# Hybrid recurrent and attention layer on 8 cores: the last two channel blocks by halves, a ring of 17, whole first transfers

## Chip, cores and metric

The kernel runs on all 8 cores of one Trainium2 chip, each on its own data, with no exchange between them. The metric is the device time in microseconds (us) of the slowest core.

## What is computed

One decoder layer on x (1, 512, 2048), float32, to float32 precision:

```
proj = x @ w_in                      # 2048 x 10752; split into q, k, v, g_attn, x_rnn, g_rnn, m_attn, m_rnn
attn = sliding_window_attention(q, k, v, sinks, rel_bias)      # 16 heads, 4 key heads, window 128
y_attn = (attn * silu(g_attn)) @ w_attn_out
xb = causal_depthwise_conv(x_rnn)    # width 4
r, i = sigmoid(xb @ w_r + b_r), sigmoid(xb @ w_i + b_i)        # 16 blocks of 128 channels
a = exp(-8 r softplus(-lam));  u = sqrt(1 - a*a) * i * xb
h = scan(h = a * h_before + u)       # over positions
y_rnn = (h * silu(g_rnn)) @ w_rnn_out
mixed = sigmoid(m_attn) * y_attn + sigmoid(m_rnn) * y_rnn
out = layer_norm(alpha * x + mixed @ w_out) * ln_g + ln_b
```

## The kernel before

Each core makes 64 of the 512 output rows. For these it needs keys and values of 192 rows, and for the recurrence x_rnn and the gates of all rows up to its own (the host shifts x so that they end at column 512). So each core reads all weights: 256 units of 128 x 1024 float32 (512 KB), some 134 MB, and it multiplies x_rnn for 512 positions.

**Transfers.** SyncE issues the units in the order of the list STREAM, each into a slot of a ring `raw` of RING = 16 slots (`raw_more` adds 16 slots in the place of `xt`, the transposed x, once the last channel block has used it). Slots are planned in Python (SLOT, BEFORE_IT, from `free_after`): before each issue `slot_free` waits until the unit that had the slot is used or split. SyncE is in order, so a wait holds up everything behind it. `gate_units` (128 KB per block) and some small tensors go through the same queue. Own units carry the weights of the products for the core's own 64 rows, groups q, ga, gr, ma, at, mr, rn, out; `own_unit` (L933) multiplies one, four instructions on two halves of the array.

**TensorE's order** is STEPS: eight steps A (`recurrence_part`, channel blocks 0 and 1, x arriving), eight steps K (`previous_keys`, `own_keys`), then blocks t = 2 to 15 with four steps each: (t, 0) and (t, 2) are the two halves (k 0 to 7, 8 to 15) of x_rnn's product, 24 instructions each (L903 to L905: high x high, high x low part of x, low part of the weights x high), with the gates of block t - 1 (`recurrent_gates`, L951 to L953) at the end of (t, 0); (t, 1) and (t, 3) each hold a batch of own units (BATCH), 5 or 6 of them. Which units come in which batch follows from BEFORE, a list of 160 entries, ten of them among the keys and 150 over 26 batches. 12 units of rn are HELD back: five for (15, 3), one for T0, the rest for the tail (TAIL, steps T0 to T7), with the last rn units and all 32 units of `out`. The tail also holds gates 15, the residual (`residual`, L930) and two transposes of `mixed`.

**ACT and DVE** split x and the weights of x_rnn and of the keys into a high and a low part (`x_high`/`x_low`, `wx_high`/`wx_low`, `kv_high`/`kv_low`). For each block ACT starts the convolution (L444), DVE adds three taps (L622), both split it again, TensorE makes the gates, and ACT and DVE make sigmoid, exp, tanh, root, scan and `h_own` (L463 to L480, L636 to L660). `rec` and `drive` have NR = 2 buffers. `group_sigmoid` (L489) reads finished groups out of the two banks `own_bank`; a group that starts waits (`bank_read`) until its bank is read. The rn unit k waits for `own_kept` of block k.

**Start.** The first x unit and two first weight units come in six pieces, of 128 to 384 KB, with rows of 1 to 3 KB per partition (L358, L361), and ACT and DVE split each piece. Seven warm-up products of zeros, 64 x 64, run before (L1007). **End.** After the last own unit: statistics, two small products (L1108, L1109), normalization, store.

```
for item in STREAM:
    free.sort(key=lambda f: f[:2])
    _, slot, before = free.pop(0)
```

Of the kernel before, what the change touches and what calls it, by code (L numbers as in the profile page):

```python
# [12 lines left out]
P = 128  # L13
# [20 lines left out]
RING = 16  # L34
# [25 lines left out]
BATCHES = [("K", j) for j in range(1, XU, 2)] + [(t, j) for t in range(2, KT - 1) for j in (1, 3)]  # L60
# [54 lines left out]
READ_AT = {g: next_step(STEP_OF[g]) for g in GROUPS if g[0] in ("q", "at")}  # L115

def wx_number(t, h):


    return t + 5 if t < 2 else 2 * t + h + 3  # L120
# [7 lines left out]
def free_after(item):  # L128

    kind, a, b = item  # L130
    if kind == "x":
        return DONE["first", a, 0] - 0.5
    if kind == "kv":
        return DONE["keys", a, 0]
    if kind == "wx" and a < 2:
        return DONE["first", (XU // 2 - 1) * b, 0] - 0.4
    if kind == "wx":
        return (DONE["rec", a, 0] if b else DONE["rec", a - 1, 1] if a > 2 else DONE["keys", XU - 1, 0]) - 0.3
# [6 lines left out]
free += [(DONE["rec", KT - 1, k // HK], RING + k, ("rec", KT - 1, k // HK)) for k in range(KT)]  # L145
# [16 lines left out]
def hybrid_layer(nc, x_units, kv_units, wx_units, own_units, gate_units, lasting, passing, one_hot,  # L162
                 ln, out):
    with ExitStack() as ctx:
# [28 lines left out]
        NR = 2  # L193
# [19 lines left out]
        ident = lasting_sb[:, 0:3 * P].rearrange("p (a n) -> p a n", a=3)  # L213
        chan_sb = lasting_sb[:, 3 * P:3 * P + 8 * KT].rearrange("p (t n) -> p t n", n=8)
        keep_sb = lasting_sb[:, 3 * P + 8 * KT:LASTING]
        scales = sb("scales", [P, 3, KT])
# [26 lines left out]
        warm = g_rnn_t[:, :, :].rearrange("p k n -> p (k n)")  # L243
        WARM_UP = 7
# [15 lines left out]
        kv_used = sem("kv_used")  # L260
        bank_read = [sem("bank_read0"), sem("bank_read1")]
        zeros_ready = sem("zeros_ready")
# [944 lines left out]
```

## Time and profile before

| | us |
|---|---|
| median of 3 runs | 448.41 (447.3 to 475.05) |
| profiled execution, its own time | 448.3 |
| its span, slowest core (core 1) | 446.5 |
| spans of the other cores | 443.7 to 445.6 |
| PE busy, PE weight loads, DVE, ACT, POOL | 429.2, 241.3, 195.1, 210.9, 7.2 |
| granted clock of the cores | 0.994 to 0.996 |
| moved by the transfers | 139.73 MB, mean 313 GB/s |

All times inside the execution count from the start of its span. PE is TensorE's matmuls, PEld its weight loads, DVE is VectorE, ACT ScalarE, POOL GpSimd, SPq SyncE as it issues transfers. A time "to landing" goes from the issue of a transfer to its last part. Matmuls overlap in the profile, so the work of a run of them is read from the starts.

### The profile page before, as it was taken

The page shows a single profiled execution, that of the slowest core. Times are in us where ns is not written, and L with a number is a line of the kernel's source. Part 1 is how long each engine was busy: PE and PEld are TensorE (multiplying, and loading weights), DVE is VectorE, ACT ScalarE, POOL GpSimd, SP SyncE. Part 2 cuts the span into 40 slices and gives each one's busy share as a digit, 9 for nine tenths or more (in the row PEclk, how much of TensorE's full clock was granted, in tenths as well). Part 3 has the DMA queues.
Part 4 walks back from the last instruction along what each step waited for, and adds up shares of the span by engine and source line. Part 5 has one row for each costly group of instructions (what it writes and reads, how often), then busy time and mean ns, then how long its engine had stood idle before and what let it go on. Part 6 is the DMA issues. An engine that isn't in the chain of part 4 may idle for free.

```text
span 446.5 us, 5029 instructions; the slowest of 8 cores (443.7 to 446.5 us)
## 1 busy us (share of the span) xinstructions
PE 429.2 (96%) x1920; PEld 241.3 (54%) x1920; DVE 195.1 (44%) x300; ACT 210.9 (47%) x277; POOL 7.2 (2%) x17
## 2 busy tenths in 40 slices
PE   8899999999999999999999999999999999998983
PEld 4674546565555555565656555655555555643321
DVE  3656644546726351534444342625252525443003
ACT  4534159644655554635364544455455555671000
POOL 0000030000000001000000000000000000000000
PEclk9999999999999999999999999999999999999997
DMA  7999999999999999999999999999999999999991
GB/s 225 314 322 342 326 294 307 330 345 335 318 320 348 336 310 300 342 327 343 338 305 322 325 328 295 309 306 321 313 316 304 310 331 317 338 344 327 326 305 54
DMA packets 41043, 139.73 MB, mean 313 GB/s; under 512 B 4683, under 2 KB 7276, under 8 KB 41020
## 3 DMA queue, kind: packets, MB, share of 16 engines
q1 hardware_dynamic: 40220, 137.27, 94.6%
q0 software_dynamic: 800, 2.15, 1.9%
q8 instruction: 15, 0.25, 0.3%
q14 instruction: 8, 0.07, 0.0%
HBM read 138.56 MB, written 0.84 MB: 312 GB/s over the span
## 4 chain that ended last, share of the span: by engine, by line
PE 80%; DMA 12%; DVE 3%; ACT 2%; SPq 2%; issue 1%; DVEq 0%
PE own_bank L940 30%; PE xr_bank L903 13%; PE xr_bank L904 11%; PE xr_bank L905 11%; PE misc L940 5%; DMA raw<-kv_units 4%; DMA raw<-own_units 4%; DMA raw<-x_units 3%; PE gate_bank L951 2%; PE gate_bank L953 2%; PE gate_bank L952 2%; SPq L371 1%; PE own_bank L921 1%; PE misc L980 1%; DVE kv_lo L609 1%
## 5 line engine op out<-in xcount | busy, mean ns | idle before, releaser
L940 PE MATMUL own_bank<-raw,x_own 128*64 128x512 f32 x512 | 115.4, 596 | 0.0
L903 PE MATMUL xr_bank<-xt,wx_hi 128*128 128x512 f32 x240 | 97.6, 407 | 2.3 <-DVE xt L604 2.3
L904 PE MATMUL xr_bank<-xt,wx_hi 128*128 128x512 f32 x240 | 94.2, 392 | 0.0
L905 PE MATMUL xr_bank<-xt,wx_lo 128*128 128x512 f32 x240 | 93.8, 391 | 0.0
L940 PEld LDWEIGHTS own_bank<-raw,x_own 128*64 128x64 f32 x512 | 34.8, 137 | 67.0 <-issue 66.6
L903 PEld LDWEIGHTS xr_bank<-xt,wx_hi 128*128 128x128 f32 x240 | 45.2, 188 | 33.6 <-issue 21.3
L622 DVE SCALAR_TENSOR_TENSOR xc<-xr_bank,lasting_sb,xc 128x511 f32<-128x511 f32 (+2 forms) x48 | 35.9, 748 | 46.2 <-ACT xc L444 45.0
L614 DVE TENSOR_TENSOR wx_lo<-raw,wx_hi 128x1024 fp32r<-128x1024 f32 x29 | 35.4, 1222 | 46.0 <-ACT wx_hi L436 45.9
L905 PEld LDWEIGHTS xr_bank<-xt,wx_lo 128*128 128x128 f32 x240 | 45.2, 188 | 10.0
L904 PEld LDWEIGHTS xr_bank<-xt,wx_hi 128*128 128x128 f32 x240 | 45.3, 189 | 8.5
L463 ACT ACTIVATE rec<-gate_bank,lasting_sb 128x512 f32<-128x512 f32 x16 | 11.0, 688 | 81.2 <-PE gate_bank L953 81.2
L636 DVE TENSOR_TENSOR drive<-drive,xc 128x512 f32<-128x512 f32 x16 | 11.1, 693 | 72.3 <-ACT drive L464 72.3
L444 ACT ACTIVATE xc<-xr_bank,lasting_sb 128x512 f32<-128x512 f32 x16 | 12.4, 774 | 61.9 <-PE xr_bank L905 61.9
L436 ACT ACTIVATE wx_hi<-raw 128x1024 fp32r<-128x1024 f32 x29 | 30.2, 1043 | 1.8 <-DMA raw<-wx_units 1.8
L940 PE MATMUL misc<-raw,h_own 128*64 128x512 f32 x128 | 28.9, 596 | 1.8 <-DVE h_own L660 1.8
L463 ACT ACT_TABLE_LOAD x16 | 20.5, 1283 | 0.3
L472 ACT ACT_TABLE_LOAD x16 | 20.5, 1283 | 0.3
L480 ACT ACT_TABLE_LOAD x16 | 20.5, 1283 | 0.3
L653 DVE TENSOR_TENSOR_SCAN norm<-rec,drive 128x512 f32<-128x512 f32 x16 | 19.6, 1225 | 1.7
L940 PEld LDWEIGHTS misc<-raw,h_own 128*64 128x64 f32 x128 | 8.7, 137 | 18.8 <-issue 16.1
L428 ACT ACTIVATE kv_hi<-raw 128x1024 fp32r<-128x1024 f32 x8 | 8.4, 1055 | 19.0 <-DMA raw<-kv_units 13.9
L940 PE MATMUL own_bank<-raw,mixed_t 128*64 128x512 f32 x64 | 15.0, 598 | 2.2 <-DMA raw<-own_units 2.0
(148 smaller groups left out, 411.3 us busy)
## 6 DMA issues: line engine op xcount, KB each, us to landing
raw<-own_units SPq DMA_DIRECT2D x192, 512.0 KB, 13.1
raw<-wx_units SPq DMA_DIRECT2D x30, 512.0 KB, 12.6
raw_more<-own_units SPq DMA_DIRECT2D x16, 512.0 KB, 15.0
raw<-kv_units SPq DMA_DIRECT2D x8, 512.0 KB, 17.7
raw<-x_units SPq DMA_DIRECT2D x7, 512.0 KB, 13.8
gate_raw<-gate_units SPq DMA_DIRECT2D x16, 128.0 KB, 15.4
ln_gb<-ln POOLq DMA_DIRECT2D x4, 256.0 KB, 10.4
raw<-wx_units SPq DMA_DIRECT2D x2, 384.0 KB, 6.9
```

Of the source, the lines that this page charges most:

```text
L436: A(split_of(t)[0][:, h, :], raw_of(("wx", t, h)), ACT.Copy).then_inc(wx_hi_ready, 1)
L444: A(xc[:, t % 2, :], xr_bank[:, t % 2, :], ACT.Identity, scale=chan_sb[:, t, 3:4], bias=chan_sb[:, t, 4:5]).then_inc(conv_begun, 1)
L463: A(rec[:, t % NR, :], gate_bank[:, 0, :], ACT.Sigmoid, bias=chan_sb[:, t, 5:6]).then_inc(sig_r_ready, 1)
L472: A(decay_sq[:, :], rec[:, t % NR, :], ACT.Exp, scale=scales[:, 2, t:t + 1]).then_inc(decay_sq_ready, 1)
L480: A(norm[:, :], norm[:, :], ACT.Sqrt).then_inc(norm_ready, 1)
L614: V.tensor_tensor(lo[:, h, :], raw_of(("wx", t, h)), hi[:, h, :], ALU.subtract).then_inc(wx_lo_ready, 1)
L622: V.scalar_tensor_tensor(xc[:, t % 2, back:S], xr_bank[:, t % 2, 0:S - back], chan_sb[:, t, 3 - back:4 - back], xc[:, t % 2, back:S], ALU. ...
L653: V.tensor_tensor_scan(norm[:, :], rec[:, t % NR, :], drive[:, t % NR, :], 0.0, ALU.mult, ALU.add).then_inc(scan_done, 1)
L903: mm(bank, hi, xt[:, k, 0, :], start=(k == 0), stop=False)
L904: mm(bank, hi, xt[:, k, 1, :], start=False, stop=False)
L905: return mm(bank, lo, xt[:, k, 0, :], start=False, stop=(k == KT - 1))
L940: ins = mm(bank[rows], tokens[:, k, :], weights[:, CHUNK * n:CHUNK * n + CHUNK], start=(k == 0 and kind != "out"), stop=(k == last))
```

## The change

- RING = 17: one slot more. Room for it comes from NR = 1 (`rec` and `drive` single) and from `lasting`, of which only one identity and the constants are transferred now; the two half-sum matrices of the end are made by DVE (`half_constants`, in step (8, 2)).
- The first units are three whole 512 KB units `first` (x tile k and the weights of blocks 0 and 1 for two k in the first and the second, weights for four k in the third), packed by the host. `first_high` and `first_low` split them; DVE copies some high parts itself. The first x tile's products run in an order of their own (`recurrence_first`), high by high before a low part is there. The warm-up is five products of 128 x 128 ones. Key unit 1 is split in two pieces.
- The last two blocks: the steps are (14,0) (14,1) (15,0) (15,1) (14,2) (14,3) (15,2) (15,3). Batches of BEFORE are in (14,1) and (15,1), (14,3) is empty; gates 13 stay behind (14,0), gates 14 go to the start of (15,3), gates 15 stay in T0. ACT's and DVE's steps follow.
- BEFORE has 155 entries (145 over the 26 batches), HELD 17; T1 has 11 units instead of 5.
- The slots in `xt`'s place open one by one, after each k of block 15 (`prefix_used`), not by eights.
- The square of the decay is a product on DVE instead of a third exp on ACT; `gates_done` counts each of the two gates.
- `query_copy`: DVE copies the queries at the start of its step (2,2), ahead of `wx_low`.

Cut to its core:

```diff
-RING = 16
+RING = 17
...
-BEFORE += [(("rn", p), k) for p in range(2) for k in range(HK)]
-HELD = [(("rn", p), k) for p in range(2) for k in range(HK, KT - 2)]
-TAIL = {0: HELD[5:6], 1: HELD[6:-1], 2: [(("rn", 0), KT - 2), (("rn", 0), KT - 1)], 3: [HELD[-1], (("rn", 1), KT - 2)],
+BEFORE += [(("rn", p), k) for p in range(2) for k in range(HK - 5 * p)]
+HELD = [(("rn", p), k) for p in range(2) for k in range(HK - 5 * p, KT - 2)]
+TAIL = {0: HELD[5:6], 1: HELD[6:-1] + [(("rn", 0), KT - 2)], 2: [(("rn", 0), KT - 1)], 3: [HELD[-1], (("rn", 1), KT - 2)],
...
-BATCHES = [("K", j) for j in range(1, XU, 2)] + [(t, j) for t in range(2, KT - 1) for j in (1, 3)]
+BATCHES = [("K", j) for j in range(1, XU, 2)] + [(t, j) for t in range(2, KT - 2) for j in (1, 3)] + [(KT - 2, 1), (KT - 1, 1)]
...
-BATCH[KT - 1, 1] = []
+BATCH[KT - 2, 3] = []
 BATCH[KT - 1, 3] = HELD[:5]
-STEPS = [(c, u) for c in "AK" for u in range(XU)] + [(t, j) for t in range(2, KT) for j in range(4)] + [("T", i) for i in range(len(TAIL))]
+LAST_TWO = [(t, j + i) for j in (0, 2) for t in (KT - 2, KT - 1) for i in range(2)]
+REC_ORDER = [(t, h) for t in range(2, KT - 2) for h in range(2)] + [(t, j // 2) for t, j in LAST_TWO if j % 2 == 0]
+STEPS = [(c, u) for c in "AK" for u in range(XU)] + [(t, j) for t in range(2, KT - 2) for j in range(4)] + LAST_TWO + [("T", i) for i in range(len(TAIL))]
...
-        STREAM.append(("x", j, 0))
-        if j in (0, XU // 2 - 1):
-            STREAM += [("wx", t, int(j > 0)) for t in range(2)]
+        STREAM += [("first", 0, 0), ("first", 1, 0)] if j == 0 else [("x", j, 0)]
+        if j == 1:
+            STREAM.append(("first", 2, 0))
+        if j == XU // 2 - 1:
+            STREAM += [("wx", t, 1) for t in range(2)]
...
-            STREAM.append(("wx", c, 1) if j == 0 else ("wx", c + 1, 0))
+            STREAM.append(("wx", *REC_ORDER[REC_ORDER.index((c, j // 2)) + 1]))
...
-free += [(DONE["rec", KT - 1, k // HK], RING + k, ("rec", KT - 1, k // HK)) for k in range(KT)]
+free += [(DONE["rec", KT - 1, k // HK] - (HK - 1 - k % HK) / HK, RING + k, ("prefix", k, 0)) for k in range(KT)]
...
-        NR = 2
+        NR = 1
...
-        warm = g_rnn_t[:, :, :].rearrange("p k n -> p (k n)")
-        WARM_UP = 7
+        warm = sig_ma[:, 0, 0:SPAN]
+        WARM_UP = 5
...
+        def kv_pieces(u):
+            return [slice(0, CHUNK), slice(CHUNK, UNIT)] if u == 1 else [slice(0, UNIT)]
...
+                elif kind == "prefix":
+                    if a % HK < HK - 1:
+                        sp_eng.wait_ge(prefix_used, a - a // HK + 1)
+                    else:
+                        sp_eng.wait_ge(items_done, DONE["rec", KT - 1, a // HK])
...
-                    sp_eng.dma_start(lasting_sb[:, :], lasting).then_inc(lasting_landed, 16)
+                    sp_eng.dma_start(lasting_sb[:, 2 * P:LASTING], lasting).then_inc(lasting_landed, 16)
...
+            def first_high(u):
+                item = ("first", u, 0)
+                act.wait_ge(landed_sem(item), landed_count(item))
+                if u < 2:
+                    A(xt[:, u, 0, :], raw_of(item)[:, 0:S], ACT.Copy).then_inc(x_hi_ready, 1)
+                for t in (1,) if u < 2 else (0, 1):
+                    hi, lo, whole = first_weights(u, t)
+                    A(hi, whole, ACT.Copy).then_inc(wx_hi_ready, 1)
...
-                    act.wait_ge(items_done, DONE["rec", t - 1, h])
-                A(split_of(t)[0][:, h, :], raw_of(("wx", t, h)), ACT.Copy).then_inc(wx_hi_ready, 1)
+                    act.wait_ge(items_done, DONE["rec", *REC_ORDER[REC_ORDER.index((t, h)) - 2]])
+                A(split_of(t)[0][:, split_half(t, h), :], raw_of(("wx", t, h)), ACT.Copy).then_inc(wx_hi_ready, 1)
...
-                act.wait_ge(gates_done, t + 1)
+                act.wait_ge(gates_done, 2 * t + 1)
                 if t >= NR:
                     act.wait_ge(scan_done, t - NR + 1)
                 A(rec[:, t % NR, :], gate_bank[:, 0, :], ACT.Sigmoid, bias=chan_sb[:, t, 5:6]).then_inc(sig_r_ready, 1)
+                act.wait_ge(gates_done, 2 * t + 2)
...
-                    act.wait_ge(norm_sq_ready, t)
-                A(decay_sq[:, :], rec[:, t % NR, :], ACT.Exp, scale=scales[:, 2, t:t + 1]).then_inc(decay_sq_ready, 1)
-                if t >= 1:
...
+                elif step == (KT - 2, 3):
+                    convolution_begin(c)
+                    gate_high(c)
+                    convolved_high(c)
+                elif step == (KT - 1, 3):
+                    convolution_begin(c)
+                    gate_sigmoids(c - 1)
+                    gate_high(c)
+                    convolved_high(c)
+                    decays(c - 1)
+                    norm_root(c - 1)
...
+            def first_low(u):
+                item = ("first", u, 0)
+                hi, lo, whole = first_weights(u, 0)
+                if u < 2:
+                    dve.wait_ge(landed_sem(item), landed_count(item))
+                    V.tensor_copy(hi, whole).then_inc(first_hi_ready, 1)
+                    dve.wait_ge(first_hi_ready, u + 1)
+                else:
+                    dve.wait_ge(wx_hi_ready, 3)
+                V.tensor_tensor(lo, whole, hi, ALU.subtract).then_inc(wx_lo_ready, 1)
+                if u < 2:
+                    x_raw = raw_of(item)[:, 0:S]
+                    dve.wait_ge(x_hi_ready, u + 1)
+                    V.tensor_tensor(xt[:, u, 1, :], x_raw, xt[:, u, 0, :], ALU.subtract).then_inc(x_lo_ready, 1)
+                    V.tensor_copy(x_own[:, u, :], x_raw[:, S - OWN:S])
...
+                dve.wait_ge(decay_ready, t + 1)
+                V.tensor_tensor(decay_sq[:, :], rec[:, t % NR, :], rec[:, t % NR, :], ALU.mult).then_inc(decay_sq_ready, 1)
+                dve.wait_ge(tanh_ready, t + 1)
...
+            def query_copy():
+                dve.wait_ge(items_done, DONE["own", ("q", 0), KT - 1])
+                bank = bank_turn(("q", 0))[0]
+                V.tensor_copy(q_tok, own_bank[:, bank, :]).then_inc(bank_read[bank], 1)
...
+                elif step == (KT - 1, 3):
+                    convolution_taps(c)
+                    gate_input(c - 1)
+                    gate_low(c)
+                    convolved_low(c)
+                    norm_square(c - 1)
+                    recurrence(c - 1)
...
+            def recurrence_first(t):
+                hi, lo = (part[:, 0, 0:P] for part in split_of(t))
+                bank = xr_bank[:, t % 2, :]
+                if t == 0:
+                    pe.wait_ge(first_hi_ready, 1)
+                    pe.wait_ge(x_hi_ready, 1)
+                else:
+                    pe.wait_ge(wx_hi_ready, 1)
+                mm(bank, hi, xt[:, 0, 0, :], start=True, stop=False)
+                pe.wait_ge(wx_lo_ready, t + 1)
+                mm(bank, lo, xt[:, 0, 0, :], start=False, stop=False)
+                if t == 0:
+                    pe.wait_ge(x_lo_ready, 1)
+                mm(bank, hi, xt[:, 0, 1, :], start=False, stop=False)
...
+                mm(gate_bank[:, 0, 0:SPAN], warm[:, 0:P], warm, start=True, stop=True)
...
+                        if c == KT - 1 and k % HK < HK - 1:
+                            ins.then_inc(prefix_used, 1)
...
-                    if h == 0:
+                    if h == 0 and c < KT - 1:
...
+                if step == (KT - 1, 3):
+                    recurrent_gates(KT - 2)
```

## Rows read from the trace of the kernel before

**Rows 1.** The page: busy us by engine, then DMA's busy tenths in 40 slices.
```profile
PE 429.2 (96%) x1920; PEld 241.3 (54%) x1920; DVE 195.1 (44%) x300; ACT 210.9 (47%) x277; POOL 7.2 (2%) x17
DMA  7999999999999999999999999999999999999991
```
**Rows 2.** Waits of PE over the span: waiting line, releaser, us, times, longest.
```profile
PE xr_bank L903 <- DVE xt L604: 2.3, 3, 1.3
...
PE own_bank L940 <- DMA raw<-own_units: 2.0, 4, 1.4
...
PE misc L940 <- DVE h_own L660: 1.8, 1, 1.8
PE misc L912 <- DVE kv_lo L609: 1.1, 1, 1.1
...
PE own_bank L940 <- ACT sig_ma L494: 0.8, 1, 0.8
```
**Rows 3.** Waits of the DMA queue on SyncE: us, times, longest.
```profile
SPq L371 <- PE own_bank L940: 170.6, 126, 7.2
```
**Rows 4.** Stretches: length, busy us of PE, PEld, DVE, ACT, POOL, clock, DMA share, GB/s.
```profile
3.00:5.50 2.50, 2.50 (x8) 1.30 (x7) 0.79 (x2) 0.63 (x1) 0.00 (x0) 1.00 0.76 51
5.50:13.00 7.50, 6.99 (x19) 4.24 (x17) 4.09 (x8) 4.16 (x6) 0.00 (x0) 1.00 0.98 363
...
346.00:354.00 8.00, 8.00 (x37) 3.58 (x36) 5.61 (x10) 5.86 (x7) 0.00 (x0) 1.00 1.06 293
354.00:380.00 26.00, 26.00 (x115) 15.88 (x114) 9.98 (x14) 11.79 (x15) 0.00 (x0) 1.00 0.98 329
392.00:434.00 42.00, 38.59 (x202) 14.15 (x198) 9.02 (x14) 7.99 (x11) 0.00 (x0) 1.00 0.99 331
```
**Rows 5.** The chain that ended last, pieces of it: start, us, what.
```profile
27.04 20.06 DMA raw<-kv_units
...
53.26 1.14 DVE kv_lo L609
...
359.34 5.30 PE misc L940 x24
...
370.34 4.44 PE misc L940 x20
...
418.37 19.32 DMA raw<-own_units
437.83 1.09 PE own_bank L940 x4
```
**Rows 6.** Line L371 in the windows 360.3:360.5, 371.3:371.5 and 290:380: issues, time to landing.
```profile
L371 SPq DMA_DIRECT2D raw<-own_units x1: 327/327/327, 360.4 to 360.4; - x1
...
DMA to landing us min/median/max: 5.9/5.9/5.9
...
L371 SPq DMA_DIRECT2D raw<-own_units x1: 328/328/328, 371.4 to 371.4; - x1
...
DMA to landing us min/median/max: 8.1/8.1/8.1
...
DMA to landing us min/median/max: 5.6/8.5/12.3
```
**Rows 7.** Timeline, DVE, ACT and PE around two blocks: start, us, instruction, idle before.
```profile
352.31 1.23 DVE L653 TENSOR_TENSOR_SCAN norm<-rec,drive 128x512 f32<-128x512 f32 x1
...
359.38 0.69 ACT L463 ACTIVATE rec<-gate_bank,lasting_sb 128x512 f32<-128x512 f32 x1 [6.33 <-PE gate_bank L953]
...
394.09 1.97 PE L930 MATMUL own_bank<-lasting_sb,x_own 128*64 128x128 f32 x32
394.20 0.69 ACT L463 ACTIVATE rec<-gate_bank,lasting_sb 128x512 f32<-128x512 f32 x1 [1.81 <-PE gate_bank L953]
...
395.48 1.28 ACT L472
...
402.75 0.23 DVE L660 TENSOR_TENSOR h_own<-norm,g_rnn_t 128x64 f32<-128x64 f32 x1
```

More of the change, by code:

```diff
@@ L132, in free_after @@
         return DONE["first", a, 0] - 0.5
+    if kind == "first":
+        return DONE["first", a // 2, 0] - 0.6
     if kind == "kv":
@@ L159, in bank_turn, with hybrid_layer @@
     return n % 2, n // 2
-def hybrid_layer(nc, x_units, kv_units, wx_units, own_units, gate_units, lasting, passing, one_hot,
+def hybrid_layer(nc, first_units, x_units, kv_units, wx_units, own_units, gate_units, lasting, passing, one_hot,
                  ln, out):
@@ L336, in slot_free @@
                     sp_eng.wait_ge(x_lo_ready, x_number(UK * a + 1))
+                elif kind == "first":
+                    sp_eng.wait_ge(wx_lo_ready, 2 * a + 2)
                 elif kind == "wx":
@@ L347, in _ @@
                     src = x_units[a]
+                elif kind == "first":
+                    src = first_units[a]
                 elif kind == "kv":
@@ L427, in kv_high @@
                     act.wait_ge(kv_used, u - 1)
-                A(kv_hi[:, u % 2, :], raw_of(("kv", u, 0)), ACT.Copy).then_inc(kv_hi_ready, 1)
+                for cols in kv_pieces(u):
+                    A(kv_hi[:, u % 2, cols], raw_of(("kv", u, 0))[:, cols], ACT.Copy).then_inc(kv_hi_ready, 1)
             def wx_high(t, h):
@@ L547, in _ @@
                         norm_root(0)
+                elif step == (KT - 1, 1):
+                    norm_root(KT - 3)
                 elif j == 1 and c != "T":
@@ L763, in sum_stats @@
                 V.bn_stats(stats[:, p, :], own_bank[:, bank_turn(("out", p))[0], :]).then_inc(stats_ready, 1)
-            V.memset(warm, 0.0).then_inc(zeros_ready, 1)
+            V.memset(warm, 1.0).then_inc(warm_ready, 1)
             for step in STEPS:
@@ L769, in _ @@
                     if j == 0:
-                        for piece in range(2):
-                            x_low_first(piece)
-                            wx_low_first(piece, 0)
-                            wx_low_first(piece, 1)
+                        first_low(0)
+                        first_low(1)
                     else:
                         x_low(j)
+                    if j == 1:
+                        first_low(2)
                     if j == XU // 2 - 1:
@@ L806, in _ @@
                         recurrence(0)
+                elif step == (KT - 1, 1):
+                    recurrence(KT - 3)
                 elif j == 1 and c != "T":
@@ L850, in _ @@
                 for g in GROUPS:
-                    if READ_AT.get(g) == step and g[0] == "q":
-                        dve.wait_ge(items_done, DONE["own", g, KT - 1])
-                        V.tensor_copy(q_tok, own_bank[:, bank_turn(g)[0], :]).then_inc(bank_read[bank_turn(g)[0]], 1)
-                    if READ_AT.get(g) == step and g[0] == "at":
+                    if READ_AT.get(g) == step:
                         attention_branch(g[1])
@@ L900, in recurrence_part @@
                 at = P * (k % HK)
-                hi, lo = (part[:, h, at:at + P] for part in split_of(t))
+                hi, lo = (part[:, split_half(t, h), at:at + P] for part in split_of(t))
                 bank = xr_bank[:, t % 2, :]
@@ L1134, in bucket_one_hot @@
     return rows
-def half_constants():
-    import numpy as np
-    same = np.eye(P, dtype=np.float32)
-    other = np.roll(same, OWN, axis=0)
-    return np.ascontiguousarray(np.stack([same, 0.5 * same + 0.5 * other, 0.5 * same - 0.5 * other], axis=1))
 def kernel(x, w_in, conv_w, conv_b, w_r, b_r, w_i, b_i, lru_lambda, sinks, w_attn_out, w_rnn_out, w_out,
```

166 lines of the change are left out of this document (92 added, 74 removed).

## The prediction

> **What bounds the kernel now.** I read the page first. TensorE is busy 96% of the span and the 16 DMA engines show 9 tenths or more in every slice but the first and the last [rows 1], so two resources look full, and the question is which of them sets the end. The waits of PE answer for TensorE: outside the warm-up and the statistics at the end it waits 8.0 us in all, 2.3 at the start for split x tiles, 1.1 for split key weights, 0.8 for a sigmoid, 1.8 for the last `h_own`, 2.0 for units of the last product [rows 2]. The rest is work, and the change takes none of it away. The DMA queue's own waits answer for the transfers: SyncE stood 170.6 us in front of slots that PE had not freed [rows 3]. So over most of the span the ring, and behind it PE, holds the transfers back. In the tail that turns round: PE uses a unit (512 KB) in 0.88 us (24 instructions of L940 are 6 units, 5.30 us), but the chain of waits ends with one transfer issued at 418.37 that landed 19.32 us later, at 437.69, then PE at 437.83 for the last unit, and 8.8 us from that landing to the end of the span [rows 5]. With the queue full it moves 331 GB/s [rows 4], 0.524 MB every 1.58 us, nearly twice what PE needs.
>
> So the end is the last landing plus 8.8 us, and the last landing is set by how early the queue stops running short. I number the units as they stand in STREAM, from 0 to 255. The last unit of before that had to wait for the ring at the end of a gap is 218: issued at 371.4 (first of the batch (14,3)), landed 8.1 later, 379.5 [rows 6]. From there 37 units need (437.69 - 379.5)/37 = 1.573 us each. That is the rate I use behind the change.
>
> **The change, part by part.**
>
> *Start.* The same 1.5 MB go as three whole transfers instead of six pieces with rows of 1 to 3 KB. Between 3 and 5.5 us the queue moved only 51 GB/s, behind that 363 [rows 4]. If the small rows made that, up to (363 - 51) x 2.5 / 363 = 2.1 us come back; if it is the start of the engines themselves, nothing. I take 0.6. `lasting` is 256 columns shorter, 131 KB, 0.4 us at 331 GB/s, ahead of x unit 6. The softplus chain loses one operation of about 0.1 us. PE's own gains here (dense warm-up, smaller memset, first matmul before the low parts, key unit 1 split in two, 1.1 us [rows 2]) are hidden: the chain that releases PE at 54.4 is the landing of key unit 4 (issued 27.04, 20.06 us in flight), its split, the softplus operations on DVE and `kv_lo` at 53.26 [rows 5], and that moves only with the transfers. So PE is earlier by 0.6 + 0.4 + 0.1 = 1.1 us from there on (bounds 0.4 and 2.6). DVE's new chain in `first_low` (copies of weights) is longer by about an operation per unit; it is covered by the same landings, and costs under 1 us if they come early.
>
> *Queries copied first, half constants on DVE, squares of the decay on DVE instead of ACT.* DVE is busy 44% and PE has no wait on any of these [rows 1, 2]; nothing. The copy goes ahead of one `wx_low`, by 0.7 us or less.
>
> *NR = 1.* The sigmoid of a block now waits for the scan of the one before. In a steady block the scan starts at 352.31 and takes 1.23, the sigmoid starts at 359.38 [rows 7], so it has 5.8 us in hand; nothing.
>
> *Shares.* BEFORE has 145 entries for the 26 batches instead of 150, so groups end in other steps. Block at(1) started in step (10,1) behind one unit and waited 0.8 us for the sigmoid of ma(1) [rows 2]; now four units (3.5 us) stand ahead of it, and the wait goes: 0.8 us of PE.
>
> *Held units and turns by halves.* HELD grows from 12 to 17 entries by my count of the lists. The last `h_own` was ready 8.8 us after its sigmoid started (394.20, to 402.75 + 0.23) [rows 7]; one operation fewer on ACT makes it 8.4. Now block 14's chain runs in front of it and, with NR = 1, holds that sigmoid until scan 14. Counted from the end of the last half, with 0.6 to 0.7 for a pass over 512 columns and 1.28 for a table load [rows 7]: convolution 0.7, table 1.3, two sigmoids 1.3, two copies 1.0, table 1.3, tanh and exp 1.3, two products on DVE 1.4, root, product and scan 0.7 + 0.7 + 1.2 = 10.9. Block 15 is ready at 10.9 + 8.4 = 19.3. PE arrives there after gates (1.4), six units (5.3), gates (1.4), the residual (1.8, L930 [rows 7]) and 11 units (9.7): 19.6. So the 1.8 us go, with 0.3 in hand; what is missed by more comes back as a wait one for one, but for the reason that follows it costs the end nothing up to some 3 us. They sit ahead of a tail that waits for transfers, so they come out of PE's chain and go into waits for DMA.
>
> *Ring of 17 and early prefix slots.* What counts is when the queue stops running short. Slots of `xt` k = 0 to 7 open during (15,0), which now is the second of the last four halves and no longer the third, one every 0.7 us (a half takes from the end of the batch at 359.34 + 5.30 to the next batch at 370.34 [rows 5]) instead of eight at once at 370.34 + 4.44 + 5.7 = 380.5. Against that, five units fewer have been consumed at any step near the end. The last gap of the queue becomes that ahead of batch (14,1). Before, that batch starts at 359.34 [rows 5], and its first free slot is taken at 360.4 [rows 6], 1.05 later. After: 359.34, less 5 x 0.883 = 4.4 for the units not done, less 0.8 and 1.1 from above, is 353.0; plus 1.05 is 354.1. By the plan that slot goes to unit 207 (the first of the batch is unit 190, plus 17). It lands 5.9 later if like the one at 360.4, 8.1 if like that at 371.4 [rows 6]; I take 6.5, nearer the first, since it too ends a gap of a full block: 360.6. Then 48 units at 1.573 are 75.5: last landing 436.1, against 437.7.
>
> **Sum.** 436.1 + 8.8 = 444.9 us of span against 446.5, so -1.6. The profiled execution took 448.3 us with its span of 446.5, 1.8 around it, and lies 0.1 under the median of the runs shown. The forecast is 448.3 - 1.6 = 446.7 us. PE alone would be done earlier: 438.9 less 1.8, 2.0, 0.8 and 1.1 is 433.2, against 436.1 + 0.1 + 1.1 = 437.3 with the landings. So PE's wait for units in the tail should grow from 2.0 to about 4 us.
>
> At this point the trace and the Trainium skill part. The row of the tail shows 331 GB/s with a queue that is never short [rows 4]. The Trainium skill, page DMA: Bandwidth & Descriptors, section Specifications, puts the limit that two cores at one memory stack leave each of them at about 358 GB/s. By that a unit would take an estimated 1.46 us and the 48 units 70 us, and PE, not the transfers, would set the end. Behind the start the rows show 293 to 331, so I go by the row.
>
> **Rivals.**
>
> *PE sets the end.* If the queue keeps ahead (a higher rate with more in flight, or an earlier end of its last gap by 3 us and more), all of PE's gains show: 446.5 - 1.8 - 2.0 - 0.8 - 1.1 = 440.8, time 442.6. For it: 17 slots and eight early ones mean more in flight. Against it: in-flight transfers were many in the tail of before too, and it still moved 331.
>
> *The held units starve the queue (slower).* Five slots more stay shut while the queue is short. Before, in 346 to 354, it moved 293 GB/s, then 329 [rows 4]. Place: units 207 to 218, between 354 and 375. Price: landing of 207 after 8.5 us, the median of 290 to 380 [rows 6], instead of 6.5, and twelve units at 524 / 293 = 1.79 us instead of 1.57, 2.6 us: together 4.6 against a gain of 1.6, so 451.3. It decides above 1.6 us.
>
> *The start does nothing.* First transfers land no earlier, only the 0.4 and 0.1 remain: 447.3, within the likeliest.
>
> *One buffer too few.* If ACT or DVE run more than 5.8 us late in each block, sigmoid and scan lock, and each of 13 blocks costs PE time; at 1 us each 459. The hand of 5.8 us speaks against it.
>
> **How the numbers follow.** Transfers set the end, with the start doing something or nothing: 0.62, from 445 to 448.6 (landing of 207 after 5.9 or 8.1, start 0 or 2.1). PE sets the end: 0.15, about 442.6 to 444.5. Starved queue: 0.17, 449 to 451.3. Locked buffers or another wait in each block: 0.04, over 457. More than 2% faster would need over 9 us, more than all waits of PE together: 0.02. Two per cent, 9 us, is about what a measurement of this kernel can tell from no change. That gives 0.02 faster, 0.94 same, 0.04 slower. The range that leaves out 2 in 10 is 442.8 to 450.2.
>
> **What would show it.** (a) PE's wait for `h_own` gone, that for the sigmoid of `sig_ma` gone, that for `raw<-own_units` about 4 us; (b) PE at the end of the keys 1.1 us earlier; (c) batch (14,1) starting near 353 and the first issue behind it near 354; (d) the last landing near 436 and 8.8 us from it to the end. It is wrong if the tail shows no waits for units (then PE was the bound), if the rate behind 360 differs from 331 GB/s, or if a wait on scan or `h_own` appears.

## The result, and the profile after

Time after: 446.42 us median of 17 runs (445.41 to 447.91), beside 448.37 us of the kernel before in the same set. The medians differ by 2.0 us; the ratio, with its 95% interval, is 0.994 [0.992, 0.996], within the 2% called the same. A second set on another chip gave 445.80 against 447.61, 1.8 us less, 0.997 [0.996, 0.999]. Some executions took 466 us and more, because the cores of one die or both ran at a lower clock in them (in the third set of experiments most did of several kernels); they are left out of every median and ratio here, and only the cores of a die that was not disturbed are used from them. The forecast was 446.7 us.

The profiled execution took 446.65 us, 444.8 of them the span of core 7, the slowest. Two rows of its page, then the spans of all cores (the last two rows are the medians of the dies):

```profile
PE 428.5 (96%) x1916; PEld 242.2 (54%) x1916; DVE 207.0 (47%) x325; ACT 201.5 (45%) x262; POOL 7.2 (2%) x17
...
DMA  7999999999999999999999999989898999999992
```
```profile
core 0: 443.0 us, clock 0.995
core 1: 443.1 us, clock 0.990
core 2: 442.8 us, clock 0.993
core 3: 442.5 us, clock 0.997
core 4: 443.1 us, clock 0.995
core 5: 444.3 us, clock 0.991
core 6: 441.7 us, clock 0.995
core 7: 444.8 us, clock 0.988
die 0 (median of its cores): 442.9 us, clock 0.994
die 1 (median of its cores): 443.7 us, clock 0.993
```

As before both resources are full [rows 1]. New is that the slowest core has the lowest clock; that of the kernel before had 0.994. More on this below.

The waits of PE on core 7, to be laid beside [rows 2]:

```profile
PE xr_bank L990 <- DVE xt L654: 2.8, 3, 2.1
PE xr_bank L1003 <- ACT xt L443: 2.1, 1, 2.1
PE misc L1044 <- DVE h_own L714: 1.4, 1, 1.4
PE own_bank L1044 <- DMA raw_more<-own_units: 1.3, 4, 0.7
...
PE own_bank L1044 <- DMA raw<-own_units: 0.4, 2, 0.2
```

The waits for `kv_lo` and for the sigmoid of `sig_ma` are gone, the one for `h_own` is not (1.8 before, 1.4 now), and the start has a new one, 2.1 us in front of the first matmul of the layer. That matmul still starts earlier, at 7.19 instead of 8.15, since the warm-up ends earlier. The stretches of [rows 4] (length, busy us of PE, PEld, DVE, ACT, POOL, clock, DMA share, GB/s):

```profile
3.00:5.50 2.50, 2.08 (x7) 1.37 (x5) 0.00 (x0) 0.00 (x0) 0.00 (x0) 1.00 0.93 247
5.50:13.00 7.50, 5.62 (x16) 3.84 (x17) 5.27 (x13) 4.07 (x7) 0.00 (x0) 0.77 0.98 302
346.00:354.00 8.00, 8.00 (x36) 5.70 (x32) 4.05 (x7) 3.23 (x4) 0.00 (x0) 1.00 0.97 339
354.00:380.00 26.00, 26.00 (x115) 16.15 (x115) 10.19 (x15) 9.53 (x13) 0.00 (x0) 1.00 1.00 330
392.00:434.00 42.00, 39.30 (x182) 12.53 (x180) 7.77 (x13) 8.09 (x10) 0.00 (x0) 1.00 1.01 336
```

Between 3 and 5.5 us the queue moves 247 GB/s instead of 51, but from 5.5 to 13 it moves 302 instead of 363: over both stretches 2.9 MB in either kernel, on these two slowest cores. The clock of 0.77 from 5.5 to 13 stands behind the wait in front of the first matmul. From 354 on the queue moves 330 and 336, about the rate of before. The chain of waits ends as it did [rows 5]: the batch (14,1), then one long transfer, then PE.

```profile
354.07 5.30 PE misc L1044 x24
...
418.43 17.57 DMA raw<-own_units
436.12 1.09 PE own_bank L1044 x4
```

The last landing is at 436.00 and the span ends 8.8 us behind it (8.8 to 9.3 on the other cores). The first issue behind the start of batch (14,1), unit 207, to be laid beside [rows 6] (line L401 in the window 355.0:355.3):

```profile
L401 SPq DMA_DIRECT2D raw<-own_units x1: 328/328/328, 355.1 to 355.1; - x1
...
DMA to landing us min/median/max: 5.3/5.3/5.3
```

So unit 207 landed at 355.12 + 5.3 = 360.4, and the 48 units behind it took (436.0 - 360.4)/48 = 1.575 us each.

**What the other cores show.** In the other profiled cores the same steps lie earlier: batch (14,1) starts between 350.7 and 352.4, unit 207 lands at 356.4 to 358.7, the last unit at 432.9 to 435.4, 1.56 to 1.61 us per unit. PE uses unit (q, 15) at 75.1 to 75.6 on six of them, where the kernel before had 76.5 to 78.3. Core 7 alone has 78.44. Over all undisturbed cores of all executions the median span is 444.05 to 444.2 us before and 442.6 to 443.1 after, 1.0 to 1.5 us less, and the slowest core of an execution is 1.5 to 1.7 us over its median core in either kernel.

### The profile page after: what moved, and what is told of

It reads as the page before. It is cut to its first block, busy times and chain, and to the rows that moved or that the text cites. A ratio compares the mean times of both kernels' runs of the same rounds, so it can differ in the third digit from the quotient of the medians.

```text
span 444.8 us, 5031 instructions; the slowest of 8 cores (441.7 to 444.8 us)
## 1 busy us (share of the span) xinstructions
PE 428.5 (96%) x1916; PEld 242.2 (54%) x1916; DVE 207.0 (47%) x325; ACT 201.5 (45%) x262; POOL 7.2 (2%) x17
## 4 chain that ended last, share of the span: by engine, by line
PE 84%; DMA 7%; ACT 3%; DVE 3%; issue 1%; SPq 1%; DVEq 0%; ACTq 0%
PE own_bank L1044 32%; PE xr_bank L990 14%; PE xr_bank L991 12%; PE xr_bank L992 12%; DMA raw<-own_units 4%; DMA raw<-x_units 3%; PE misc L1044 3%; PE own_bank L1025 2%; PE gate_bank L1056 1%; PE gate_bank L1055 1%; PE gate_bank L1057 1%; SPq L401 1%; PE misc L1016 1%; PE misc L1018 1%; PE misc L1017 1%
## 5 line engine op out<-in xcount | busy, mean ns | idle before, releaser
L476 ACT ACTIVATE xc<-xr_bank,lasting_sb 128x512 f32<-128x512 f32 x16 | 12.4, 775 | 75.5 <-PE xr_bank L992 75.5
L1044 PE MATMUL misc<-raw,h_own 128*64 128x512 f32 x96 | 22.0, 596 | 0.0
L460 ACT ACTIVATE kv_hi<-raw 128x1024 fp32r<-128x1024 f32 (+1 forms) x9 | 8.5, 958 | 18.5 <-PE misc L1018 8.8
L1044 PE MATMUL own_bank<-raw_more,mixed_t 128*64 128x512 f32 x64 | 15.0, 598 | 1.3 <-DMA raw_more<-own_units 1.3
L660 DVE TENSOR_TENSOR kv_lo<-raw,kv_hi 128x1024 fp32r<-128x1024 f32 (+1 forms) x9 | 9.8, 1103 | 11.9 <-ACT kv_hi L460 11.8
```

The lines of the kernel that those rows point to most:

```text
L476: A(xc[:, t % 2, :], xr_bank[:, t % 2, :], ACT.Identity, scale=chan_sb[:, t, 3:4], bias=chan_sb[:, t, 4:5]).then_inc(conv_begun, 1)
L1044: ins = mm(bank[rows], tokens[:, k, :], weights[:, CHUNK * n:CHUNK * n + CHUNK], start=(k == 0 and kind != "out"), stop=(k == last))
```

## The experiments

Twelve kernels ran, four to a set, each set on a chip of its own with the kernel before beside it. I compare medians, ratios to the kernel before of the same set, and the median span of all undisturbed cores ("median core"). For that the changed kernel has 443.1 in the run of the result and 442.6 in the second set; it did not run in the first and the third, so differences to it are given as a range or hold to some 0.5 us. The kernel before has 444.2, 444.05 and 444.1 in the three sets. The edits are cut to the lines that matter.

### Do transfers set the end? Half the bytes, then half the work

Half the bytes of the last product (both matmuls of such a unit then read the half that was fetched):

```
-                sp_eng.dma_start(raw_of(item), src).then_inc(...)
+                if kind == "own" and a[0] == "out":
+                    sp_eng.dma_start(raw_of(item)[:, 0:CHUNK], src[:, 0:CHUNK]).then_inc(...)
```

> The changed kernel with each of the 32 units of the last product (w_out) fetched as half a unit, 256 KB, and both of its matmuls reading that half: the last product is computed with half of its weights, everything else is unchanged, and PE has the same instructions. Theory (transfers set the tail): the queue has 8.4 MB less to move, so the last landing is no longer late, PE's waits for raw_more (1.3 to 2.2 us on the cores of the changed kernel) go to 0, and the end moves by that much and no more: 446.4 - 1.7 = about 444.7 us (444.2 to 445.1). The wait for h_own (1.4) stays, for it has nothing to do with transfers. Rival (PE sets the end, the late units are noise of the profile): 446.4, no change. Rival (transfers were slowing PE's own work as well): below 443.5.

Measured: 442.04 us, 0.988 [0.986, 0.990]; median core 439.1, 3.5 to 4.0 less than the changed kernel, where 1.7 were expected. The waits of PE on its slowest core are those of the start, of the statistics, and this one:

```profile
PE misc L1047 <- DVE h_own L717: 1.3, 1, 1.3
```

No wait for `raw_more` is left: the last landing is at 409.2 to 410.9, some 20 us ahead of PE's last unit, so PE sets the end here. The gain is also below the 443.5 us of the second rival, in which transfers slow PE's own work. The starts of the units decide between that and a wait that the view of waits undercounts. In the changed kernel, core 7, the timeline of the last units (start, us, instruction, idle before) is:

```profile
430.54 1.08 PE L1044 MATMUL own_bank<-raw,mixed_t 128*64 128x512 f32 x4 [0.24 <-DMA raw<-own_units]
432.33 1.08 PE L1044 MATMUL own_bank<-raw_more,mixed_t 128*64 128x512 f32 x4 [0.71 <-DMA raw_more<-own_units]
433.62 1.08 PE L1044 MATMUL own_bank<-raw_more,mixed_t 128*64 128x512 f32 x4 [0.22 <-DMA raw_more<-own_units]
```

A unit that stands alone is drawn 1.08 us long, since the ends of matmuls are modelled; in a row of units that are all there, the next starts 0.86 us behind. By the starts PE lost 1.79 - 0.86 = 0.93 us at 432.33, where the view says 0.71. Summed from unit 240 on, PE lost 3.0 us on core 7 and 2.7 to 4.2 on the others, against 1.5 to 3.2 before. On core 0 PE took 35.6 us from the use of unit (rn 0, 15) to the last unit, less 4.0 lost is 31.6, and with half the bytes it took 31.57 on every core. So PE's own work was not slower, and the rival is out: the view of waits undercounts.

Half the work instead, with all the bytes:

```
-                for n in range(2):
+                for n in range(1 if kind == "out" and k < KT - 1 else 2):
```

> The changed kernel with one matmul instead of two for 30 of the 32 units of the last product, so half of that product is left out; all transfers unchanged. PE's work in the tail falls by 30 x 0.43 = 12.9 us. Theory (transfers set the end): last landing unchanged at 433 to 436, the end 8.8 us behind it, time 446.4 less 0.4 at most (the last unit is whole), so 446.0 to 446.5. Rival (PE sets the end): 433 to 436 us of time, some 10 us less.

Measured: 446.48 us, 0.998 [0.997, 1.000]; median core 443.1, within 0.5 us of the changed kernel. Some 13 us of PE's work out of the tail change nothing. So the last landing sets the end of the changed kernel, and PE's slack against it is 3 to 4 us.

### The seventeenth slot

```
-RING = 17
+RING = 16
```

> The changed kernel with 16 slots in the ring, as before; nothing else. Theory (the last landing is the landing of the unit freed at the first unit of batch (14,1) plus 1.57 us for each unit behind it): that slot now goes to unit 206 instead of 207, 49 units behind it instead of 48, so the end is 1.6 us later: 448.0 us (447.5 to 448.6), and PE's waits for raw_more grow from 1.7 to about 3.3. Rival (in the steady part PE and the queue are matched and the slot is worth little): 446.4 to 446.8.

Measured: 447.75 us, 1.000 [0.999, 1.002]; median core 444.4, 1.3 to 1.8 more. The last landing came at 435.6 on a typical core instead of 433.8. One slot is worth about one unit's transfer time, by the rule of the last landing. Without it the whole change measures as nothing against the kernel before.

### The wait for `h_own` that stayed

The timeline of ACT and of DVE around block 15 in the changed kernel (core 7):

```profile
391.82 1.28 ACT L495 ACT_TABLE_LOAD   x1 [2.13 <-DVE norm L707]
393.11 0.69 ACT L495 ACTIVATE rec<-gate_bank,lasting_sb 128x512 f32<-128x512 f32 x1
```
```profile
390.52 1.22 DVE L707 TENSOR_TENSOR_SCAN norm<-rec,drive 128x512 f32<-128x512 f32 x1
...
401.30 0.23 DVE L714 TENSOR_TENSOR h_own<-norm,g_rnn_t 128x64 f32<-128x64 f32 x1
```

ScalarE waits 2.13 us for scan 14 and only then loads the sigmoid's table, behind the square root's. My 8.4 us began with the sigmoid itself and left out that load. One sigmoid over a single column ahead of the wait brings the load forward:

```
+                if t == KT - 1:
+                    A(decay_sq[:, 0:1], chan_sb[:, 0, 0:1], ACT.Sigmoid)
                 if t >= NR:
```

> The changed kernel with one added sigmoid over a single column on ScalarE in front of the wait for scan 14, so that the table load of 1.28 us ahead of block 15's sigmoids is done while ScalarE waits for that scan (in the changed kernel it starts at 391.82, behind the scan's end at 391.74). Theory: block 15's chain is 1.3 us shorter, h_own 15 is ready at 380.64 + 19.6 = 400.2 instead of 401.5, PE's wait for it falls from 1.4 to about 0.1, and PE's waits for raw_more grow by the same 1.3: no change of the end, 446.4 (446.1 to 446.6). Rival (PE sets the end): 445.1.

Measured: 446.60 us, 0.997 [0.996, 0.999]; median core 443.05. No core of the profiled execution has a wait for `h_own` any more, and the waits for `raw_more` on its cores are 1.7 to 4.1 us instead of 1.3 to 2.2. A wait of 1.3 us was taken off PE and the end stayed where it was, as the theory has it.

### The control

> The changed kernel itself once more, as the control of this set: 446.4 us (446.0 to 446.9), 1.2 us under the kernel before by the median core's span (443.1 against 444.25 in the runs so far). By core and execution, one core in seven should show a mean clock of 0.991 or less and a span 1.5 us over the others, against one in fifty of the kernel before.

Measured: 445.80 us as told above. Cores at a clock of 0.991 or less: 8 of 84 here and 20 of 136 in the first set, against 6 of 508 of the kernel before (1 in 8, against 1 in 85).

### Fewer held units

Each held unit keeps a slot shut, and costs the landings 1.573 - 0.883 = 0.69 us, for the first free slot of batch (14,1) goes to a unit one place earlier. Each covers 0.88 us of PE's wait for `h_own`.

```
-BEFORE += [(("rn", p), k) for p in range(2) for k in range(HK - 5 * p)]
+BEFORE += [(("rn", p), k) for p in range(2) for k in range(HK)]
```

> The changed kernel with 12 held units instead of 17: five units of the attention-free branch (rn, 1), k = 3 to 7, go back among the batches. Theory (landings set the end while PE has slack): batch (14,1) starts 4.4 us later, but its first slot goes to unit 212 instead of 207, so landings are 5 x 1.573 - 4.4 = 3.45 us earlier; block at(1) starts again behind one unit in step (10,1) and waits 0.8 us for a sigmoid, so 2.65 remain. PE reaches h_own 15 five units earlier and waits 1.4 + 4.4 = 5.8 us there. By the starts of the units PE has been 4.1 us ahead of the landings at the end (typical core; 3.0 on core 7): 4.4 + 0.8 against that is 1.1 over, so PE sets the end and it is 1.1 us later: 447.5 us (446.8 to 448.2), with no wait for raw_more left. Rival (only transfers count, as the prediction's rule alone would have it): 443.8. Rival (the held units starve the queue and going back helps): below 445.

Measured: 450.61 us, 1.007 [1.005, 1.010]; median core 446.2. Landings went as expected: the last at 429.1 to 433.0, some 2.5 us earlier, and PE was the bound. But the median core ended 2.0 to 2.5 us later than reckoned, and the time 3.1. The waits and the stretches (core 0) tell why:

```profile
PE misc L1044 <- DVE h_own L714: 5.7, 1, 5.7
```
```profile
395.00:400.00 5.00, 3.12 (x16) 0.81 (x12) 1.39 (x2) 4.94 (x7) 0.00 (x0) 1.00 0.98 347
400.00:405.00 5.00, 1.23 (x4) 0.53 (x6) 2.92 (x5) 1.14 (x2) 0.00 (x0) 0.67 1.00 339
405.00:410.00 5.00, 5.00 (x18) 1.32 (x14) 1.38 (x2) 0.49 (x1) 0.00 (x0) 0.65 1.03 277
410.00:415.00 5.00, 5.00 (x28) 1.84 (x26) 1.38 (x2) 0.57 (x2) 0.00 (x0) 1.00 0.94 306
```

Behind the idle 5.7 us TensorE's granted clock is 0.65 to 0.67 of 2.4 GHz on average for ten microseconds, a mix of its two levels 1.2 and 2.4, and PE does 18 matmuls in 5 us instead of 26 to 28. All 40 cores had a clock of 0.991 or less. From the use of unit (rn 0, 15) to the last unit PE took 33.9 us here on core 0 and 31.57 in the kernel with half the bytes: 2.3 us. The wait costs its length and a slow clock behind it.

### Block 15 in a place of its own, and 13 held units

```
-        sb("rest_of_split_place", [P, 2, CHUNK])
+        rest_of_split_place = sb("rest_of_split_place", [P, 2, CHUNK])
+        def rec_of(t):
+            return rest_of_split_place[:, 0, :] if t == KT - 1 else rec[:, t % NR, :]
-                if t >= NR:
+                if NR <= t < KT - 1:
```

and the same for `drive`, with `range(HK - p)` in place of `range(HK - 5 * p)`. The two edits did not run apart.

> The changed kernel with two edits: block 15's sigmoids are written to 4 KB that lie unused beside z instead of rec and drive, so they no longer wait for scan 14 (ScalarE goes on right behind block 14's root, 2.1 us earlier), and 13 held units instead of 17. Theory: landings 4 x 0.69 = 2.8 us earlier; PE passes h_own 15 at 3.5 + 18.7 instead of 20.9 us behind the old end of the last half, 1.3 later, out of 3.0 to 4.1 us of slack against the landings. Both then end together, 1.7 to 2.8 us earlier: 444.2 us (443.6 to 444.9). Rival (a size in the chain of block 15 is wrong, PE waits longer there): 445.5 and more, with a wait for h_own over 3.5 us. Rival (transfers need the early issue and gain nothing by fewer held units): 446.4.

Measured: 444.69 us, 0.994 [0.992, 0.996]; median core 441.85, 0.75 to 1.25 under the changed kernel. Landings came at 430.3 to 433.2. Four of the eight cores lost clock again behind a wait of 2.7 us. On core 1:

```profile
400.00:405.00 5.00, 2.66 (x8) 0.83 (x10) 3.52 (x5) 0.00 (x0) 0.00 (x0) 0.82 0.99 333
405.00:410.00 5.00, 5.00 (x24) 1.60 (x22) 1.38 (x2) 0.60 (x1) 0.00 (x0) 0.84 0.99 306
```

and 33.2 us from unit (rn 0, 15) to the last, where three that kept the clock took 31.6. The same wait, with or without the loss. So I filled it:

```
+                        if k == KT - 1 and p == 0:
+                            pe.wait_ge(sig_i_ready, KT)
+                            for _ in range(5):
+                                mm(gate_bank[:, 0, 0:SPAN], warm[:, 0:P], warm, start=True, stop=True)
```

> The kernel own_buffer_held13 with five added matmuls of the warm-up kind (0.43 us each, into the gate bank, which is free by then) in PE's wait for h_own 15, so 2.2 of the 2.7 us in which it stood idle are filled. Theory (that wait cost more than its length on the cores on which the granted clock then fell to 0.82 to 0.84 for 10 us: from the use of unit (rn 0, 15) to the last unit 33.2 us on four cores, 31.56 on the others): the clock stays, all cores take 31.56, the median core's span goes from 441.75 to 440.0 to 440.5 and the time from 444.7 to 443.3 us (442.8 to 443.9), that is 4.2 us under the kernel before, and cores at a mean clock of 0.991 or less go from 22 in 48 to under one in five. Rival (the clock falls for another reason): 444.7. Rival (the added work delays h_own's unit): over 445.

Measured: 0.989 [0.987, 0.992], from only two undisturbed executions, 442.77 and 443.01 us, against 447.9 us of the kernel before. The median core is at 440.65 us (32 cores, all within 440.0 and 441.6), 2.0 to 2.4 under the changed kernel and 3.4 under the kernel before. The spans, and PE's waits behind 330 us on its slowest core:

```profile
core 4: 441.0 us, clock 0.996
core 5: 440.8 us, clock 0.992
core 6: 440.3 us, clock 0.996
core 7: 440.5 us, clock 0.996
```
```profile
PE misc L1230 <- DVE moments L966: 1.1, 1, 1.1
PE misc L1050 <- DVE h_own L720: 0.3, 1, 0.3
```

All eight cores took 31.6 to 31.9 us from unit (rn 0, 15) to the last, and the last unit was used 0.1 to 1.3 us behind its landing: PE and the queue end together. With the same wait filled, no core lost its clock, so the idle engine, and not the wait as such, cost the 1.7 us. This is the fastest of the kernels here that leave nothing out. The step between, with `range(HK - 3 * p)` and nothing filled:

> Block 15's sigmoids in the unused 4 KB, and 15 held units, nothing filled. PE's wait for h_own 15 should be about 2 x 0.88 - 0.8 = 1.0 us, shorter than the 1.4 of the changed kernel, so no clock is lost there; landings are 2 x 0.69 = 1.4 us earlier, PE has slack against them, so landings set the end: 1.4 us under the changed kernel, about 444.4 to 444.7 us, 3.2 us under the kernel before. Rival (held units do not move the landings): as the changed kernel, 445.9 to 446.4.

Measured: median core 441.45 (36 cores), 1.2 to 1.6 under the changed kernel; 444.17 and 446.3 us in the two undisturbed executions, too few for a ratio. The wait was 1.0 us on core 0, the last landing 432.3 to 432.9 on four of the cores. On these four the held units price the landings as reckoned. On three of the others (433.5 to 435.4) PE was late from the start, with unit (q, 15) at 77.1 to 78.6. The last, core 3 (434.7), had a normal start, 75.5, and 1.63 us per unit behind unit 209; why is open.

### The start: filled, and cut up again

```
+                        for _ in range({2: 2, 4: 2, 10: 3}.get(k, 0)):
+                            mm(gate_bank[:, 0, 0:SPAN], warm[:, 0:P], warm, start=True, stop=True)
                         pe.wait_ge(x_lo_ready, x_number(k))
```

> The changed kernel with seven added matmuls of the warm-up kind (zeros, into the gate bank, 0.43 us each at the full clock) in front of PE's waits for x units 1, 2 and 5 (2, 2 and 3), where it stands idle for 1.4 to 2.1 us. Theory (late landings leave PE idle, the granted clock then falls to 0.5 to 0.7 for a stretch of 4 to 5 us, as on core 7, and that core is the slowest): fewer cores at a mean clock of 0.991 or less, from one in seven to one in twenty or less, median core unchanged within 0.3 us, the slowest core's span 0.3 to 0.8 us less: 445.9 us (445.5 to 446.4). Rival (the clock falls whatever PE does): the same share of slow cores, 446.4. Rival (the added matmuls delay PE on every core): median core later by up to 1 us.

Measured: 447.02 us, 0.999 [0.997, 1.000]; median core 444.1, 1.0 to 1.5 more. The last rival held: PE used unit (q, 15) at 75.9 to 77.1 instead of the control's 74.2 to 75.7, although key unit 4 landed as early as in the control (42.5 to 44.3). So in the changed kernel PE, and not key unit 4, sets the pace of the start. Cores at a low clock were 5 of 96 instead of 28 of 220, which fits the theory, but bought nothing. (The added matmuls multiply ones here, not zeros as the expectation has it.) What happens on a core that falls behind is seen on core 7 of the changed kernel (stretches):

```profile
7.00:11.00 4.00, 3.81 (x10) 2.65 (x11) 3.23 (x11) 2.35 (x5) 0.00 (x0) 0.58 0.95 256
...
20.00:25.00 5.00, 2.90 (x12) 2.10 (x12) 3.41 (x6) 3.18 (x3) 0.00 (x0) 0.97 1.00 347
25.00:30.00 5.00, 5.00 (x17) 3.89 (x17) 4.11 (x7) 2.33 (x3) 0.00 (x0) 0.69 1.02 326
30.00:35.00 5.00, 5.00 (x24) 4.14 (x23) 0.00 (x0) 0.00 (x0) 0.00 (x0) 1.00 1.01 322
```

The core loses its clock twice. The first time is behind the 2.1 us in front of the first matmul, which no edit here fills. The second time PE idles 2.1 us for x unit 5, the clock is 0.69 in the stretch behind it, and 17 matmuls run where 24 do at full clock, some 1.5 us lost.

The three first transfers cut into eight again:

```
+                if kind == "first":
+                    for cols in ((0, 512), (512, 768), (768, 1024)) if a < 2 else ((0, 512), (512, 1024)):
+                        sp_eng.dma_start(raw_of(item)[:, cols[0]:cols[1]], src[:, cols[0]:cols[1]]).then_inc(...)
```

> The changed kernel with the three first transfers cut into eight by columns again (rows of 1 and 2 KB instead of 4 KB), all waited for as a whole; same bytes, same splits. If the small rows made the slow start of the kernel before (78 GB/s in its first 4 us against 131 to 185 of the changed kernel, key unit 4 landed at 45.5 against 43.5 on a typical core), then key unit 4 lands about 45 and PE uses unit (q 0, 15) at 76.5 to 77 instead of 75.5: the median core 0.8 to 1.5 us later, 447 us. Rival (the order and the single queue made it, the rows don't matter): key unit 4 at 43.5, 445.8.

Measured: 446.96 us, 0.998 [0.997, 1.000]; median core 443.7 (mean 443.5, against 442.7 and 443.1), 0.4 to 1.1 more. Key unit 4 landed at 43.2 to 45.6, in the middle at 44.8, between the 43.5 and the 45.5 of the expectation, and 41% of the cores had the low clock. The slow start of the kernel before is back in part. This is core 5, the one with the lowest rate from 4 to 7 us:

```profile
0.00:4.00 4.00, 2.81 (x7) 2.25 (x8) 0.27 (x1) 1.28 (x1) 0.20 (x4) 1.00 0.39 116
4.00:7.00 3.00, 1.82 (x5) 0.91 (x3) 0.00 (x0) 0.00 (x0) 0.00 (x0) 1.00 0.74 80
```

In the first 4 us its cores moved 111 to 138 GB/s, where those of the changed kernel moved 134 to 192 and those of the kernel before 55 to 80. So the pieces explain only a part of the slow start. The edit also takes eight issues instead of three, each some 0.43 us on SyncE, so short rows and later issues are not told apart. Together they cost a typical core 0.4 to 1.1 us.

### The prefix slots, one by one or eight at once

```
-free += [(DONE["rec", KT - 1, k // HK] - (HK - 1 - k % HK) / HK, RING + k, ("prefix", k, 0)) for k in range(KT)]
+free += [(DONE["rec", KT - 1, k // HK], RING + k, ("rec", KT - 1, k // HK)) for k in range(KT)]
```

> The changed kernel with the slots under the split x tiles opened eight at once at the end of each last half, instead of one behind each tile. Unit 213 is then issued when the half (15,0) has ended, some 4.8 us later than the 360.3 of core 7, when three transfers are still in flight. A unit issued into a short queue took 5.3 to 6.5 us to land, and 213 would land 5.7 later if issued at the half's end, so theory: the queue just stays filled, 0 to 0.8 us lost, 446.1 us for 445.8 of the control. The early slots one by one are worth little; the turn by halves is what brings the first eight forward. Rival (they carry the gain): 447.5 and more, a gap of the transfers of 1.5 us and more behind unit 212.

Measured: 446.61 us in the only undisturbed execution; median core 442.55 (mean 442.6 of 32 cores), no more than the changed kernel. On core 4, of the undisturbed die of the profiled execution (the queue's timeline), the first slot under `xt` is filled at 361.85, by unit 214:

```profile
351.87 5.37 SPq L401 DMA_DIRECT2D raw<-own_units  x7
361.85 5.01 SPq L401 DMA_DIRECT2D raw_more<-own_units  x7
```

On the same core of the changed kernel these slots are filled from 357.19 on, unit 213 first:

```profile
357.19 3.10 SPq L401 DMA_DIRECT2D raw_more<-own_units  x5
```

Unit 214 was issued at 357.89 there, 4.0 us earlier, and landed at 368.64 against 368.93. Four units were still in flight at its late issue and six at its early one, and the landing hardly moved.

## Why the prediction came out as it did

**The end is the last landing plus 8.8 us: right.** The last landing was forecast at 436.1 and came at 436.0 on core 7, at 1.575 us per unit against 1.573. Half the bytes and half the work settle it. The Trainium skill, page DMA: Bandwidth & Descriptors, section Specifications, has a limit of about 358 GB/s for a core, by which a unit would take an estimated 1.46 us. The tail shows 336, so the measurement decides. The rival in which PE sets the end is out, and its time of 442.6 is about what the kernel with half the bytes took (442.04).

**But the time came out so close by two errors that cancel.** Batch (14,1) started at 354.0, not 353.0, and unit 207 was issued at 355.1, not 354.1. It landed 5.3 us later and not 6.5: 360.4 against 360.6. That the two cancel was luck.

**The step on the start missed.** I took 1.1 us for all cores alike. In the profiled execution typical cores got 1.6 by the use of unit (q, 15), the slowest got nothing (78.44 against 78.30), and the rival "the start does nothing" was true of that core. The cover I named, the landing of key unit 4, is gone: it comes 1.4 to 2.3 us earlier on a typical core, `kv_lo` is waited for 0.2 us at most, and PE's own pace counts. PE now waits for late x units and then runs at a low clock on one core in eight, against one in 85; on core 7 this happened twice. That this holds back the time of all executions is not shown: the time of the slowest core fell by 1.8 to 2.0 us and the median core's span by 1.0 to 1.5, so over all executions the slowest core gained no less than the typical one.

**The step on the held units missed by a term.** "So the 1.8 us go, with 0.3 in hand": 1.4 stayed. PE arrived as forecast (R + 19.5, with R = 380.64 the end of the last half), but block 15 was ready at R + 20.9 and not 19.3, since the table load of 1.28 us in front of its first sigmoid was missing in the 8.4. The Trainium skill, page ScalarE: Activation LUTs, section Table sets: the hidden batching unit, counts a load for each change between functions of different sets, at about 2.7 us. The trace agrees on the load. Here it took 1.28 us, and the sigmoid stands straight behind it, at 393.11, so the rows decide on the cost. That the wait costs the end nothing was right, as the added column shows.

**The sigmoid of `sig_ma`: right**, that wait is gone. **One buffer: right** for the steady blocks, no wait in them; only block 15 pays for it, behind scan 14.

**PE's wait for units: about 4 us forecast.** The view of waits shows 1.7, which would be a miss; by the starts of the units it is 3.0 on core 7 and 4 on a typical one.

**Ring and early slots: one half right.** The slot is worth 1.3 to 1.8 us. Opening the first eight slots one by one is worth nothing. What the turn by halves brings by itself was not tried alone.

**The starved queue did not come**: 339 GB/s in 346 to 354, and 330 behind. Yet its core is true in small: five held units cost the landings 2.5 us, and a kernel with four fewer, block 15 out of the way and the wait filled is the fastest.

## What to carry to other kernels

Where both resources are full, ask which one ends last, and take bytes and work out of the tail in turn before pricing anything: here one of the two moved nothing. Read the slack of the other engine from the starts of its instructions, not from the waits alone. Price an idle stretch of TensorE at its length plus the slow clock that can follow it. Where PE must wait anyhow, filling the wait with unused matmuls can pay, as in front of `h_own`; where the engine has no slack they cost their own time, as at the start. Look at the slowest core and the typical core apart, and over many executions: one profiled execution showed a slowest core that gained nothing at the start, and the times of all executions did not bear that out.

## What was not expected of the hardware

The granted clock fell behind waits of 2.1 us on core 7 of the changed kernel (to 0.58 over 4 us and to 0.69 over 5 us), 2.7 us (0.82 to 0.84 over 10 us, on four cores of eight) and 5.7 us (0.65 to 0.67 over 10 us on core 0, a mean clock of 0.991 or less on all), and did not behind the 1.3 us for `h_own` in the kernel with half the bytes (31.6 us from unit (rn 0, 15) to the last on all eight cores), nor behind the 1.8 us for `h_own` in the kernel before. The length alone does not decide: core 6 of the changed kernel waited 2.1 us up to 15.8 us and kept a clock of 1.00 over the 10 us behind it. Five filling matmuls in the wait of 2.7 us kept it at full level on all eight cores.
